# A fourth raw weight buffer, and two tensors moved into the middle stage's zone, in a one-step hybrid decoder layer

## The chip, the cores and the metric

The kernel runs on all eight cores of one Trainium2 chip. Each core takes 256 of the 2048 prompt rows and one of the eight sample requests (4 rows), so it works on N = 260 columns; every core reads all weights itself, and the cores don't talk to each other. The metric is the device time in microseconds of the slowest core.

## The reference

One layer of a decoder, float32 (cut to what matters):

```python
def decoder_layer(x, S0, mem_k, mem_v, lb, ...):
    hn = rmsnorm(x, g_mix)
    zq, zf, zi, zg, zu, zv = split(hn @ w_in)            # 6 blocks of 512 columns
    q, f, k, v = silu(zq), lb + (1 - lb) * sigmoid(zf), (1 - lb) * sigmoid(-zf), zi
    S_new, o = hgrn2_scan(S0, q, k, log(f), v)           # S_t = diag(f_t) S_{t-1} + k_t v_t^T, o_t = S_t^T q_t
    o_hg = rms(o) * hg_norm_g * sigmoid(zg)
    u, vn = gelu(zu), layernorm(gelu(zv), ln_v_g, ln_v_b)
    o_cm = u * (tril(W_s) @ vn + b_s)                    # inside chunks of 128 rows, 4 groups
    x = x + concat([o_hg, o_cm]) @ w_out
    x = x + cross_attention(rmsnorm(x, g_cross), mem_k, mem_v) @ w_co   # 4 heads, 256 memory tokens
    x = x + square(relu(rmsnorm(x, g_mlp) @ w_up)) @ w_down             # 1024 -> 4096 -> 1024
    return x, S_new, vn
# mem_k, mem_v = rmsnorm(mem_prompt, g_mem) @ w_ck, @ w_cv; y = rmsnorm_final(x)
```

A core needs the recurrent state S at its first row; it makes it from all rows ahead of its own (14 chunks of 128 rows), of which it needs zf and zi alone.

## The kernel before

**Arithmetic.** Each float32 operand is split into a rounded part (`hi`) and its remainder (`lo`), and a product is three TensorE passes (lo·hi, hi·lo, hi·hi; `passes`, line 349).

**Weights.** All weights are cut into 128 pairs of 256 x 512 floats (512 KB), in the order in which they are used: pairs 0 to 3 are `ck0`, 4 to 7 `ck1` (memory keys), 8 to 11 `zf`, 12 to 15 `zi`, then `zv`, `zq`, `zu`, `zg`, the output projection, cross attention, and the MLP. A pair n goes through four engines. SP issues its load into raw buffer n % RAW (`weights`, line 242). ACT rounds it to `hi` (`feed`, line 762; line 777, or 774 where the gain is multiplied in). DVE takes raw minus `hi` as `lo` (its own `feed`, line 1111; line 1123 or 1120) and counts the semaphore `w_lo`. PE waits for `w_lo` of the pair. Pairs 8 to 15 go to `res_hi` and `res_lo`, which stay in place for the whole first stage; all others go through a ring of four `hi`/`lo` buffers. A raw buffer is free again when DVE has made `lo` of the pair in it, so SP's load of pair n waits for `w_lo` of pair n - RAW, with RAW = 3.

**Three stages.** At first come the memory keys (`ck0`, `ck1`), and the loading of `zf` and `zi`. Then a loop runs over the 14 chunks of earlier rows (`project`, `projections`, `suffix`, `whole`, `state`): each chunk's x is read transposed (`xr`) and by rows (`xn`), and its q-free part of the recurrence is added up. `zone` is memory that the stages use one after the other; the first zone holds the chunk's buffers and `res_hi`, `res_lo`. The middle stage (second zone) works on the core's own columns: projections, the recurrence within 128-row chunks by 8 levels (`level`, `args`, `decayed`, `keep`), the gating with `ws_t` (spatial weights, lower triangle) and `bs_row`. Third come cross attention and the MLP.

**Order.** Each engine's program is a list written by hand, which it works through strictly in order. SP's queue carries weight pairs, chunk loads (`chunk`, `chunk_rows`) and `mem_again` (memory tokens read a second time) in one list: a load that waits for a raw buffer holds all loads behind it. POOL's queue carries the small constants at the start, `s0s` and `bs_row` behind `own_done`, and the stores. The constants count `consts_in`; 15 of them are waited for by PE, ACT and DVE ahead of `zf`.

Of the kernel before, what the change touches and what calls it, by code (L numbers as in the profile page):

```python
# [25 lines left out]
P = 128  # L26
# [47 lines left out]
        _last = _name  # L74
    PAIRS += len(KS[_name])
RING = 4
RAW = 3


def ring(n):  # L80
# [9 lines left out]
def program(nc, I, O):  # L90
# [24 lines left out]
    with ctx:  # L115
# [4 lines left out]
        ident, ones = sb("ident", [P, P]), sb("ones", [P, P])  # L120
        later, others = sb("later", [P, P], F32R), sb("others", [P, P], F32R)
        block_masks = sb("block_masks", [P, SMALL, B])
        att_blocks = sb("att_blocks", [P, NCH, H, B])
        lb_row, oml_row = sb("lb_row", [P, HW]), sb("oml_row", [P, HW])
        lb_t, oml_t, hgg, lng, lnb = (sb(n, [P, H]) for n in ("lb_t", "oml_t", "hgg", "lng", "lnb"))
        lbp_t = sb("lbp_t", [P, 2, H])
        mem_rstd = sb("mem_rstd", [P, MT])
        g_mix, g_cross, g_mem, g_mlp, g_final = (sb(n, [P, KD]) for n in ("g_mix", "g_cross", "g_mem", "g_mlp", "g_final"))
        ws_t = sb("ws_t", [P, G, P])
        x = sb("x", [P, KD, N])  # L130
        a_hi = sb("a_hi", [P, KD, N], F32R)
        with ExitStack() as y:
# [6 lines left out]
        with ExitStack() as z:  # L139
            xr = sb("xr", [P, 2, KD, P], F32, z)  # L140
            xh, xl = sb("xh", [P, 2, KD, P], F32R, z), sb("xl", [P, 2, KD, P], F32R, z)
            xn = sb("xn", [P, 2, D], F32, z)
            with ExitStack() as y:
                kk, ff = sb("kk", [P, 2, HW], F32, y), sb("ff", [P, 2, HW], F32, y)
                lf_hi, lf_lo = sb("lf_hi", [P, 2, HW], F32R, y), sb("lf_lo", [P, 2, HW], F32R, y)
                kd = sb("kd", [P, 2, HW], F32, y)
                vp = sb("vp", [P, 3, HW], F32, y)
                pss = [sb(f"pss{i}", [P, CH], F32, y) for i in range(5)]
            with ExitStack() as y:
                sq0 = sb("sq0", [P, KD, N], F32, y)  # L150
                mk_out = sb("mk_out", [P, 2, 1024], F32, y)
                tri, tril = sb("tri", [P, P], F32, y), sb("tril", [P, P], F32, y)
            sb("zone_p", [P, 13 * HW + 96], F32, z)
            res_hi = sb("res_hi", [P, 2, KD, 512], F32R, z)
            res_lo = sb("res_lo", [P, 2, KD, 512], F32R, z)

        with ExitStack() as z:
            k_t, b_t, q_t, v_t = (sb(n, [P, H, N], F32, z) for n in ("k_t", "b_t", "q_t", "v_t"))
            lvl = [sb(f"lvl{i}", [P, H, N], F32, z) for i in range(4)]
            vv, gate = sb("vv", [P, H, N], F32, z), sb("gate", [P, H, N], F32, z)  # L160
            s0 = sb("s0", [P, H, P], F32, z)
            att = sb("att", [P, NCH + 1, H, P], F32, z)
            att_s = sb("att_s", [DS, H, DS], F32, z)
            v_tok = sb("v_tok", [P, NCH, HW], F32, z)
            e_last = sb("e_last", [P, H, NCH + 1], F32, z)
            red1 = sb("red1", [P, N], F32, z)

            sb("below_weights", [P, 128], F32, z)
            vs_tok = sb("vs_tok", [DS, HW], F32, z)
            s0s = sb("s0s", [P, H, P], F32, z)  # L170
            u = sb("u", [P, H, N], F32, z)
            qe, o_t = sb("qe", [P, H, N], F32, z), sb("o_t", [P, H, N], F32, z)
            sq1 = sb("sq1", [P, H, N], F32, z)
            vn_tok, vns_tok = sb("vn_tok", [P, NCH, HW], F32, z), sb("vns_tok", [DS, HW], F32, z)
            kd_t = sb("kd_t", [P, H, N], F32, z)
            kd_tok, kds_tok = sb("kd_tok", [P, NCH, HW], F32, z), sb("kds_tok", [DS, HW], F32, z)
            tmp1 = sb("tmp1", [P, H, N], F32, z)
            b_hi, b_lo = sb("b_hi", [P, KD, N], F32R, z), sb("b_lo", [P, KD, N], F32R, z)
            bs_row = sb("bs_row", [P, G, P], F32, z)
            mem_again = sb("mem_again", [P, KD, NM], F32, z)  # L180
            mv_hi, mv_lo = b_hi[:, :, 0:NM], b_lo[:, :, 0:NM]

# [113 lines left out]
        @block.gpsimd  # L296
        def _(pool):
            with nc.allow_non_contiguous_dma(reason="small constants"):
                pool.dma_start(ones[:], I["c_ones"]).then_inc(S("ones_in"), 16)
                for dst, src in ((g_mix[:], I["g_mix"]), (ident[:], I["c_ident"]), (tri[:], I["c_tri"]), (tril[:], I["c_tril"]),  # L300
                                 (block_masks[:], I["c_block_masks"]), (lbp_t[:], I["lb_t"]),
                                 (lb_row[:], I["lb_rows"][0:1, :].broadcast_to([P, HW])),
                                 (oml_row[:], I["lb_rows"][1:2, :].broadcast_to([P, HW])),
                                 (hgg[:], I["hg_norm_g"]), (lng[:], I["ln_v_g"]), (lnb[:], I["ln_v_b"]),
                                 (g_cross[:], I["g_cross"]), (g_mlp[:], I["g_mlp"]), (g_final[:], I["g_final"]),
                                 (ws_t[:], I["w_s_t"])):
                    pool.dma_start(dst, src).then_inc(S("consts_in"), 16)
            for c in range(2):
                pool.wait_ge(S("mk_out_ready"), c + 1)
                pool.dma_start(O["mk"][:, 4 * c:4 * c + 4, :], mk_out[:, c, :].rearrange("p (a m) -> p a m", m=NM)  # L310
                               ).then_inc(S("mk_stored"), 16)

            pool.wait_ge(S("state_ready"), 1)
            nc.gpsimd.memset(att_s[:], 0.0)
            nc.gpsimd.memset(att_blocks[:], 0.0)
            nc.gpsimd.memset(att[:], 0.0).then_inc(S("att_zero"), 1)
            pool.wait_ge(S("own_done"), 2)
            pool.dma_start(s0s[:], I["state"]).then_inc(S("states_in"), 16)
            pool.dma_start(bs_row[:].rearrange("p g t -> p (g t)"), I["b_s"].broadcast_to([P, G * P])).then_inc(S("bias_in"), 16)

            pool.wait_ge(S("vn_ready"), 1)
            pool.dma_start(O["vn"], vv[:, :, OWN:N]).then_inc(S("vn_stored"), 16)

            pool.wait_ge(S("levels_done"), LEVELS)
            pool.wait_ge(S("kd_own_ready"), 1)
            pool.wait_ge(S("qe_ready"), 1)
            pool.wait_ge(S("mk_stored"), 32)

            for dst, src, into, after in ((mk, O["mk"], "keys_in", "o_done"), (kt_s, I["kt_s"], "keys_in", "o_ss"),
                                          (v_s, I["v_s"], "values_in", "wo1_out")):  # L330
                pool.wait_ge(S(after), 1)
                pool.dma_start(dst[:], src).then_inc(S(into), 16)
            pool.wait_ge(S("states_ready"), 2)
            pool.dma_start(O["s"], s0[:]).then_inc(S("s_stored"), 16)
            pool.dma_start(O["ss"], s0s[:]).then_inc(S("s_stored"), 16)
            for c in range(2):
                pool.wait_ge(S("mv_out_ready"), c + 1)
                pool.dma_start(O["mv"][:, :, c * 512:c * 512 + 512], mv[:, :, c * 512:c * 512 + 512]
                               ).then_inc(S("mv_stored"), 16)
            pool.wait_ge(S("s_stored"), 32)  # L340
            pool.wait_ge(S("mv_stored"), 32)
# [3 lines left out]
        def _(pe):  # L345
# [126 lines left out]
                                         stop=(i == CH - 1), skip_group_check=True)  # L472
                m.then_inc(S("state_done"), 1)

            pe.wait_ge(S("consts_in"), 15 * 16)

            pe.wait_ge(S("mk_out_ready"), 1)
            project(0, 0)
# [102 lines left out]
                m = nc.tensor.transpose(ps[0:DS, 6, g * P:g * P + P], vv[:, g, OWN:N], ident[:])  # L581
            m.then_inc(S("vn_transposed"), 1)
            features("zg", 0, a_hi, a_lo, part=range(2, 3))
            pe.wait_ge(S("vn_tok_ready"), 1)
            for c in range(NCH):
                for g in range(G):
# [166 lines left out]
        def _(act):  # L753
# [8 lines left out]
            def feed(upto):  # L762

                for n in range(fed[0], upto):
# [3 lines left out]
                    hi, _ = pair_of(n)  # L768
                    if job_of(n)[0] in SCALED:
                        if n == FIRST["zf"]:  # L770
                            act.wait_ge(S("consts_in"), 15 * 16)
                        p = job_of(n)[1]
                        for k in range(2):
                            m = nc.scalar.activation(hi[:, k, :], w_raw[:, n % RAW, k, :], ACT.Copy,  # L774
                                                     scale=g_mix[:, 2 * p + k:2 * p + k + 1])
                    else:
                        m = nc.scalar.copy(hi, w_raw[:, n % RAW])  # L777
# [329 lines left out]
        def _(dve):  # L1107
# [66 lines left out]
            memory_keys(0)  # L1174
            feed(8)

            dve.wait_ge(S("consts_in"), 15 * 16)
            nc.vector.tensor_tensor(lb_row[:], lb_row[:], oml_row[:], ALU.subtract)
            nc.vector.tensor_tensor(lb_t[:], lbp_t[:, 0, :], lbp_t[:, 1, :], ALU.subtract).then_inc(S("lb_args"), 1)

            nc.vector.tensor_copy(later[:], tri[:])
            nc.vector.tensor_tensor(others[:], ones[:], tri[:], ALU.subtract)
            nc.vector.tensor_tensor(ws_t[:], ws_t[:], tril[:, None, :].to_broadcast([P, G, P]), ALU.mult)

            def x_low(i):
                dve.wait_ge(S("x_high"), i + 1)
# [161 lines left out]
            decayed(3)  # L1348
            decayed(4)
            feed(FIRST["zg"] + 2)  # L1350
            variance(var[:], ps[:, 7, 0:N], HW, "ln_var")
            keep(2)
            scaled(u[:], 0, "w_used", used("zu")[1], "zu_out")
# [17 lines left out]
            nc.vector.tensor_tensor(kd_t[:], kd_t[:], k_t[:], ALU.mult).then_inc(S("kd_own_ready"), 1)  # L1371
            nc.vector.tensor_tensor(qe[:], qe[:], q_t[:], ALU.mult).then_inc(S("qe_ready"), 1)

            dve.wait_ge(S("bias_in"), 16)
            dve.wait_ge(S("mix_done"), 1)
            for c in range(NCH):
                nc.vector.tensor_tensor(tmp1[:, :, c * P:c * P + P], ps[:, 4 + c, :].rearrange("p (g t) -> p g t", t=P), bs_row[:], ALU.add)
# [264 lines left out]
```

## Time and profile before

| what | value |
|---|---|
| median of 2 runs | 676.26 us (665.04 and 687.49) |
| profiled execution | 666.25 us |
| its span (slowest core, core 2) | 664.2 us; the cores have 656.4 to 664.2 us |
| PE busy | 622.5 us (94%) |
| DVE, ACT busy | 377.8 us (57%), 337.1 us (51%) |
| chain that ended last | PE 76%, DVE 8%, DMA 7%, ACT 5%, issue 2% |
| read from HBM | 89.80 MB, 141 GB/s over the span |

The span is what one core's first and last instruction enclose; the execution's own time is 2.05 us longer. A busy share is an average over the stages. In the slices of the profile (16.6 us each) PE is under 90% in the first five, in the twentieth and in the last, so that the first 80 us or so have another limit than most of the rest.

### The profile page before, as it was taken

The numbers are of one execution on the slowest core, as the hardware profiler recorded it, in microseconds if no ns is written. First come the engines' busy times: TensorE is split into PE (matmuls) and PEld (weight loads), VectorE is DVE, ScalarE is ACT, GpSimd is POOL, SyncE is SP. The second block draws the span as 40 slices with busy tenths as digits, with TensorE's granted clock in tenths as the row PEclk, the third lists the DMA queues.
The fourth block names the chain that finished last, engine by engine and source line by source line (L and its number), as shares of the span: only waits on it lengthen the run. The fifth ranks groups of instructions, "written<-read, shape, count | busy, mean of one in ns | idle before, by whom it ended". The sixth has DMA issues, their size and how long they took to land.

```text
span 664.2 us, 10791 instructions; the slowest of 8 cores (656.4 to 664.2 us)
## 1 busy us (share of the span) xinstructions
PE 622.5 (94%) x4600; PEld 570.8 (86%) x4600; DVE 377.8 (57%) x525; ACT 337.1 (51%) x461; POOL 17.5 (3%) x35
## 2 busy tenths in 40 slices
PE   3787799999999999997999999999999999999994
PEld 3775688888788799997989996899999999999994
DVE  2673614354553533986978878325766665544456
ACT  3574725646556447755574555525554545433331
POOL 5000000000000000000000000000000000000000
PEclk9899799999999999997999999979999999999998
DMA  8687522222241200353255553624555656555531
GB/s 228 167 270 229 192 94 96 65 93 95 64 159 41 86 1 10 126 153 129 66 176 203 193 172 114 221 96 128 187 162 182 199 167 214 188 176 182 186 96 64
DMA packets 26494, 94.18 MB, mean 142 GB/s; under 512 B 3360, under 2 KB 4416, under 8 KB 25808
## 3 DMA queue, kind: packets, MB, share of 16 engines
q1 hardware_dynamic: 24416, 86.03, 40.1%
q0 software_dynamic: 2032, 7.47, 3.3%
q8 instruction: 36, 0.59, 0.4%
q14 instruction: 10, 0.08, 0.0%
HBM read 89.80 MB, written 3.69 MB: 141 GB/s over the span
## 4 chain that ended last, share of the span: by engine, by line
PE 76%; DVE 8%; DMA 7%; ACT 5%; issue 2%; DVEq 0%; SPq 0%; ACTq 0%
PE ps L349 66%; DMA w_raw<-in_w_all 7%; DVE w_lo L1123 2%; PE ps L471 2%; PE ps L711 1%; ACT w_hi L777 1%; PE ps L672 1%; PE ps L700 1%; DVE res_lo L1120 1%; ACT res_hi L774 1%; PE ps L538 1%; ACT L758 1%; ACT kk L856 1%; DVE ff L1218 1%; PE ps L454 1%
## 5 line engine op out<-in xcount | busy, mean ns | idle before, releaser
L1123 DVE TENSOR_TENSOR w_lo<-w_raw,w_hi 128x1024 fp32r<-128x1024 f32 x104 | 124.9, 1222 | 92.4 <-ACT w_hi L777 92.2
L349 PE MATMUL ps<-a_lo,w_hi 128*128 128x260 f32 (+1 forms) x512 | 148.9, 291 | 16.2 <-DVE w_lo L1123 13.7
L777 ACT CAST w_hi<-w_raw 128x1024 fp32r<-128x1024 f32 x104 | 106.8, 1047 | 98.8 <-PE ps L349 62.9
L349 PE MATMUL ps<-a_hi,w_lo 128*128 128x260 f32 (+1 forms) x512 | 147.2, 288 | 0.0
L349 PE MATMUL ps<-a_hi,w_hi 128*128 128x260 f32 (+1 forms) x512 | 146.6, 286 | 0.0
L349 PEld LDWEIGHTS ps<-a_lo,w_hi 128*128 128x128 f32 x512 | 98.9, 193 | 17.9 <-DVE w_lo L1123 14.1
L349 PE MATMUL ps<-res_lo,xh 128*128 128x512 f32 x224 | 91.3, 407 | 10.1 <-DVE res_lo L1120 6.5
L349 PEld LDWEIGHTS ps<-a_hi,w_lo 128*128 128x128 f32 x512 | 99.0, 193 | 0.1
L349 PEld LDWEIGHTS ps<-a_hi,w_hi 128*128 128x128 f32 x512 | 99.0, 193 | 0.0
L349 PE MATMUL ps<-res_hi,xh 128*128 128x512 f32 x224 | 90.0, 402 | 0.0
L349 PE MATMUL ps<-res_hi,xl 128*128 128x512 f32 x224 | 89.8, 401 | 0.0
L349 PE MATMUL ps<-h_hi,w_hi 128*128 128x260 f32 x256 | 72.3, 282 | 0.0
L349 PE MATMUL ps<-h_lo,w_hi 128*128 128x260 f32 x256 | 72.3, 282 | 0.0
L349 PE MATMUL ps<-h_hi,w_lo 128*128 128x260 f32 x256 | 72.3, 282 | 0.0
L349 PEld LDWEIGHTS ps<-res_lo,xh 128*128 128x128 f32 x224 | 43.2, 193 | 21.8 <-DVE res_lo L1120 8.1
L349 PEld LDWEIGHTS ps<-res_hi,xh 128*128 128x128 f32 x224 | 43.1, 192 | 10.3
L349 PEld LDWEIGHTS ps<-res_hi,xl 128*128 128x128 f32 x224 | 43.3, 193 | 9.8
L349 PEld LDWEIGHTS ps<-h_hi,w_lo 128*128 128x128 f32 x256 | 48.2, 188 | 0.0
L349 PEld LDWEIGHTS ps<-h_lo,w_hi 128*128 128x128 f32 x256 | 48.2, 188 | 0.0
L349 PEld LDWEIGHTS ps<-h_hi,w_hi 128*128 128x128 f32 x256 | 48.2, 188 | 0.0
L877 ACT ACTIVATE kd<-ps 128x512 f32<-128x512 f32 x14 | 8.4, 598 | 59.4 <-PE ps L455 59.4
L349 PE MATMUL ps<-b_lo,w_hi 128*128 128x260 f32 x128 | 36.7, 287 | 1.0 <-DVE w_lo L1123 1.0
(285 smaller groups left out, 986.4 us busy)
## 6 DMA issues: line engine op xcount, KB each, us to landing
w_raw<-in_w_all SPq DMA_DIRECT2D x128, 512.0 KB, 4.4
xr<-in_x_pre_t SPq DMA_DIRECT2D x14, 512.0 KB, 4.4
xn<-in_x_pre SPq DMA_DIRECT2D x14, 512.0 KB, 4.4
x<-in_x_own_t SPq DMA_DIRECT2D x1, 1040.0 KB, 6.8
x<-in_mem_t SPq DMA_DIRECT2D x4, 256.0 KB, 9.4
out_mk<-mk_out POOLq DMA_DIRECT2D x2, 512.0 KB, 6.4
mem_again<-in_mem_t SPq DMA_DIRECT2D x1, 1024.0 KB, 6.7
mk<-out_mk POOLq DMA_DIRECT2D x1, 1024.0 KB, 9.1
```

Source lines behind the costliest of these rows:

```text
L349: m = nc.tensor.matmul(out, l, r, start=first and i == 0, stop=last and i == 2)
L454: nc.tensor.matmul(ps[:, 5, :], later[:], lf_lo[:, i % 2, :], start=(i == 0), stop=False, skip_group_check=True)
L471: m = nc.tensor.matmul(ps[:, 7, c], kd[:, i % 2, c], vp[:, i % 3, c], start=(i == 0 and h == 0), stop=(i == CH - 1), skip_group_check=True)
L538: m = nc.tensor.matmul(ps[out, 4 + l % 3, a * n:a * n + n], keys[:, h, first:first + B], queries[:, h, cols], start=True, stop=True)
L672: m = nc.tensor.matmul(ps[out, 4 - 4 * half + c, a * NM:a * NM + NM], q8[:, 2 * h + d, cols], keys[:, 2 * h + d, :], start=(d == 0), stop= ...
L700: m = nc.tensor.matmul(ps[:, 7, i * DS:i * DS + DS], v_s[:, t, i * P:i * P + P], p_ts[:, h * MT + t, :], start=(t == 0), stop=(t == MT - 1))
L711: m = nc.tensor.matmul(ps[:, ca_bank(h), d * OWN:d * OWN + OWN], mv[:, t, c], p_t[:, h * MT + t, :], start=(t == 0), stop=(t == MT - 1))
L758: nc.scalar.preload_act_table_set(name)
L774: m = nc.scalar.activation(hi[:, k, :], w_raw[:, n % RAW, k, :], ACT.Copy, scale=g_mix[:, 2 * p + k:2 * p + k + 1])
L777: m = nc.scalar.copy(hi, w_raw[:, n % RAW])
L877: nc.scalar.activation(kd[:, i % 2, :], ps[:, 5, :], ACT.Exp).then_inc(S("e_ready"), 1)
L1123: m = nc.vector.tensor_tensor(lo, raw, hi.bitcast(F32), ALU.subtract)
```

## The change

`RAW` becomes 4: pairs are loaded into four raw buffers in turn, and SP's load of pair n waits for `w_lo` of pair n - 4. In the first block of SP's list, which puts one weight pair behind each quarter of the memory tokens, four pairs instead of three go out without a wait. To make room, two tensors leave the memory that all stages share. `att_blocks` (the small attention blocks, 1 KB per partition) takes the place of a filler in the middle stage's zone; it is zeroed by POOL at the same point as before. `ws_t` (2 KB per partition) lies in the same zone, so it can't be read at the start any more: its DMA goes from the end of POOL's constants to a point behind `own_done`, between `s0s` and `bs_row`; its triangle mask `lower` (before: `tril`, in the first zone) stays in place; and DVE's multiplication of the two goes from the list ahead of the first chunk to a point behind `feed(FIRST["zg"] + 2)`. `bias_in` now counts two DMAs, `consts_in` 14 instead of 15, and PE waits for the new `ws_ready` ahead of the gating.

```diff
-RAW = 3
+RAW = 4
...
-        att_blocks = sb("att_blocks", [P, NCH, H, B])
+        lower = sb("lower", [P, P])
...
-        ws_t = sb("ws_t", [P, G, P])
...
-                tri, tril = sb("tri", [P, P], F32, y), sb("tril", [P, P], F32, y)
+                tri = sb("tri", [P, P], F32, y)
...
-            sb("below_weights", [P, 128], F32, z)
+            att_blocks = sb("att_blocks", [P, NCH, H, B], F32, z)
...
             bs_row = sb("bs_row", [P, G, P], F32, z)
+            ws_t = sb("ws_t", [P, G, P], F32, z)
...
-                                  (g_cross[:], I["g_cross"]), (g_mlp[:], I["g_mlp"]), (g_final[:], I["g_final"]),
-                                 (ws_t[:], I["w_s_t"])):
+                                 (g_cross[:], I["g_cross"]), (g_mlp[:], I["g_mlp"]), (g_final[:], I["g_final"])):
                     pool.dma_start(dst, src).then_inc(S("consts_in"), 16)
...
             pool.dma_start(s0s[:], I["state"]).then_inc(S("states_in"), 16)
+            pool.dma_start(ws_t[:], I["w_s_t"]).then_inc(S("bias_in"), 16)
             pool.dma_start(bs_row[:].rearrange("p g t -> p (g t)"), I["b_s"].broadcast_to([P, G * P])).then_inc(S("bias_in"), 16)
...
-            pe.wait_ge(S("consts_in"), 15 * 16)
+            pe.wait_ge(S("consts_in"), 14 * 16)
...
             features("zg", 0, a_hi, a_lo, part=range(2, 3))
+            pe.wait_ge(S("ws_ready"), 1)
             pe.wait_ge(S("vn_tok_ready"), 1)
...
-            nc.vector.tensor_tensor(ws_t[:], ws_t[:], tril[:, None, :].to_broadcast([P, G, P]), ALU.mult)
...
             feed(FIRST["zg"] + 2)
+            dve.wait_ge(S("bias_in"), 32)
+            nc.vector.tensor_tensor(ws_t[:], ws_t[:], lower[:, None, :].to_broadcast([P, G, P]), ALU.mult).then_inc(S("ws_ready"), 1)
             variance(var[:], ps[:, 7, 0:N], HW, "ln_var")
...
-            dve.wait_ge(S("bias_in"), 16)
+            dve.wait_ge(S("bias_in"), 32)
```

SP's list at the start of the program, before (`w_raw` is a weight pair, `x` a quarter of the memory tokens, `xr` and `xn` the two readings of a chunk):

```order
L263 DMA x<-in_mem_t 128x2x256
L246 DMA w_raw<-in_w_all 128x1024 [waits w_lo] x5
L252 DMA xr<-in_x_pre_t 128x1024
L246 DMA w_raw<-in_w_all 128x1024 [waits w_lo] x4
L252 DMA xr<-in_x_pre_t 128x1024
L246 DMA w_raw<-in_w_all 128x1024 [waits w_lo] x2
L258 DMA xn<-in_x_pre 128x1024 x2
L246 DMA w_raw<-in_w_all 128x1024 [waits w_lo] x2
```

The same place of the changed kernel:

```order
L263 DMA x<-in_mem_t 128x2x256
L246 DMA w_raw<-in_w_all 128x1024
L246 DMA w_raw<-in_w_all 128x1024 [waits w_lo] x4
L252 DMA xr<-in_x_pre_t 128x1024
L246 DMA w_raw<-in_w_all 128x1024 [waits w_lo] x4
L252 DMA xr<-in_x_pre_t 128x1024
L246 DMA w_raw<-in_w_all 128x1024 [waits w_lo] x2
L258 DMA xn<-in_x_pre 128x1024 x2
L246 DMA w_raw<-in_w_all 128x1024 [waits w_lo] x2
```

Pair 3 no longer waits; the sequence of the loads is the same, and each later load of a pair waits for the `w_lo` that one pair less has counted.

DVE's list in the middle stage, before (the last `lo` of `zg`'s first two pairs, the variance of the layer norm, `keep`, the eviction of `zu`):

```order
L1120 SCALAR_TENSOR_TENSOR w_lo<-w_raw,g_mix,w_hi 128x512
L1150 TENSOR_SCALAR var<-ps 128x260 [waits sum_done]
L1316 COPY_PREDICATED att_blocks<-block_masks,ps 128x256 [waits att_kept,levels_done]
L1266 TENSOR_TENSOR u<-ps,rb 128x1040 [waits w_used]
L1316 COPY_PREDICATED att_blocks<-block_masks,ps 128x256 [waits att_kept,levels_done] x2
```

The same place of the changed kernel:

```order
L1121 SCALAR_TENSOR_TENSOR w_lo<-w_raw,g_mix,w_hi 128x512
L1352 TENSOR_TENSOR ws_t<-ws_t,lower 128x512 [waits bias_in]
L1151 TENSOR_SCALAR var<-ps 128x260 [waits sum_done]
L1316 COPY_PREDICATED att_blocks<-block_masks,ps 128x256 [waits att_kept,levels_done]
L1266 TENSOR_TENSOR u<-ps,rb 128x1040 [waits w_used]
L1316 COPY_PREDICATED att_blocks<-block_masks,ps 128x256 [waits att_kept,levels_done] x2
```

The mask multiplication has come in between, with a wait for the two DMAs of `bias_in`; line numbers behind it are one or two higher.

## Rows read from the trace of the kernel before

**Rows 1.** First part of the page: busy time of each engine.

```profile
PE 622.5 (94%) x4600; PEld 570.8 (86%) x4600; DVE 377.8 (57%) x525; ACT 337.1 (51%) x461; POOL 17.5 (3%) x35
```

**Rows 2.** PE's waits in the first 90 us: us in total, times, longest.

```profile
PE ps L349 <- DVE w_lo L1123: 13.7, 3, 10.4
PE ps L349 <- DVE res_lo L1120: 6.5, 3, 3.0
PE ps L349 <- ACT vp L869: 3.6, 1, 3.6
```

**Rows 3.** The same view of the whole span.

```profile
PE ps L349 <- DVE w_lo L1123: 14.7, 4, 10.4
```

**Rows 4.** Stretches (core 2): length, busy us, granted clock, DMA share, GB/s.

```profile
10.00:20.00 10.00, 8.31 (x53) 8.11 (x54) 4.45 (x7) 3.00 (x4) 0.00 (x0) 1.00 0.90 266
20.00:30.00 10.00, 7.91 (x52) 7.57 (x50) 6.77 (x9) 5.66 (x6) 0.00 (x0) 0.83 0.43 136
30.00:40.00 10.00, 9.56 (x81) 9.57 (x82) 8.18 (x15) 5.22 (x7) 0.55 (x1) 1.00 0.95 272
28.61:63.14 34.53, 28.71 (x167) 24.67 (x165) 20.77 (x31) 17.57 (x24) 1.09 (x2) 0.95 0.87 251
434.00:441.00 7.00, 7.00 (x24) 6.01 (x24) 1.42 (x2) 1.13 (x2) 0.08 (x1) 0.51 0.40 138
```

**Rows 5.** Timeline of SP: start, us (of a merged row, first to last).

```profile
10.35 18.59 SPq L246 DMA_DIRECT2D w_raw<-in_w_all  x5
...
28.61 0.33 SPq L246 DMA_DIRECT2D w_raw<-in_w_all  x1
```

**Rows 6.** Timeline of DVE, first stage: `lo` of pairs 3, 4 and 5, 6.

```profile
23.22 1.22 DVE L1123 TENSOR_TENSOR w_lo<-w_raw,w_hi 128x1024 fp32r<-128x1024 f32 x1 [0.94 <-ACT w_hi L777]
...
27.36 2.35 DVE L1123 TENSOR_TENSOR w_lo<-w_raw,w_hi 128x1024 fp32r<-128x1024 f32 x2
...
32.86 1.22 DVE L1123 TENSOR_TENSOR w_lo<-w_raw,w_hi 128x1024 fp32r<-128x1024 f32 x1
```

**Rows 7.** Chain that ended last, in order of time: start, us, what.

```profile
53.74 9.40 DMA w_raw<-in_w_all
...
66.00 1.67 PE ps L349 x6
...
76.80 14.05 PE ps L349 x48
...
105.63 11.15 PE ps L349 x48
```

**Rows 8.** Timeline of PE: first matmul of `ck1`, first of the chunk projections.

```profile
30.44 0.39 PE L349 MATMUL ps<-a_lo,w_hi 128*128 128x256 f32 x1 [0.52 <-DVE var L1150]
...
41.85 0.40 PE L349 MATMUL ps<-res_lo,xh 128*128 128x512 f32 x1
```

**Rows 9.** DMA issues of the first 60 us: size, us to landing.

```profile
ws_t<-in_w_s_t POOLq DMA_DIRECT2D x1, 256.0 KB, 10.4
```

**Rows 10.** Timelines of DVE and POOL around the moved work.

```profile
38.06 0.68 DVE L1183 TENSOR_TENSOR ws_t<-ws_t,tril 128x512 f32<-128x512 f32 x1
...
303.22 0.43 DVE L1150 TENSOR_SCALAR var<-ps 128x260 f32<-128x260 f32 x1 [1.42 <-PE ps L399]
...
288.27 0.55 POOL L319 DMA_DIRECT2D bs_row<-in_b_s  x1
```

**Rows 11.** Cores 0 and 4: their chains around 304 us.

```profile
304.07 4.27 issue
...
301.72 4.29 issue
```

**Rows 12.** Cores 0 and 4: us of `mem_again` from issue to landing.

```profile
DMA to landing us min/median/max: 8.4/8.4/8.4
...
DMA to landing us min/median/max: 5.9/5.9/5.9
```

**Rows 13.** Cores: us from first to last instruction, mean granted clock.

```profile
core 5: 663.1 us, clock 0.980
```

More of the change, by code:

```diff
@@ L299, in _ @@
                 pool.dma_start(ones[:], I["c_ones"]).then_inc(S("ones_in"), 16)
-                for dst, src in ((g_mix[:], I["g_mix"]), (ident[:], I["c_ident"]), (tri[:], I["c_tri"]), (tril[:], I["c_tril"]),
+                for dst, src in ((g_mix[:], I["g_mix"]), (ident[:], I["c_ident"]), (tri[:], I["c_tri"]), (lower[:], I["c_tril"]),
                                  (block_masks[:], I["c_block_masks"]), (lbp_t[:], I["lb_t"]),
@@ L770, in feed @@
                         if n == FIRST["zf"]:
-                            act.wait_ge(S("consts_in"), 15 * 16)
+                            act.wait_ge(S("consts_in"), 14 * 16)
                         p = job_of(n)[1]
@@ L1175, in _ @@
             feed(8)
-            dve.wait_ge(S("consts_in"), 15 * 16)
+            dve.wait_ge(S("consts_in"), 14 * 16)
             nc.vector.tensor_tensor(lb_row[:], lb_row[:], oml_row[:], ALU.subtract)
```

## The prediction

> **What bounds the kernel now.** I read the page's busy times first, then PE's waits, first of the start and then of the whole span, then the stretches, and last the timelines of SP and DVE where the waits lie. PE is busy for 622.5 of 664.2 us [rows 1], so 41.7 us are all that any change off PE can win. In the first 90 us PE waits 13.7 us for `w_lo` and 6.5 us for `res_lo` [rows 2]. Of the 13.7 us, 10.4 are the one wait for the very first pair; so 3.3 + 6.5 = 9.8 us are waits for later weights. In the whole span the sum for `w_lo` is 14.7 us [rows 3]: behind the start PE waits for weights for 1.0 us in all. A fourth raw buffer can pay at the start, and nowhere else.
>
> There the DMA engines are the limit, but not throughout: their share is 0.90 from 10 to 20 us, 0.43 from 20 to 30, and 0.95 from 30 to 40 [rows 4]. The hole has its reason in SP's list. Five weight loads (pairs 3 to 7) are merged into one row that begins at 10.35 us; the last of them, pair 7, goes out at 28.61 us [rows 5]. DVE ends `lo` of pair 4 at 27.36 + 1.22 = 28.58 us [rows 6]: pair 7 was held until a raw buffer came free, and the first chunk and all later pairs stood behind it.
>
> What the loads cost is read from the chain. The load of pair 15, the last of the first stage, takes 9.40 us from 53.74 us and lands at 63.14 us; PE runs the six matmuls that its last quarter needs from 66.00 to 67.67 us, and starts the next chunk at 76.80 us [rows 7]. The 9.13 us between are evictions, gates and logarithms of the first two chunks on ACT and DVE, which begin when those matmuls end; the change doesn't touch them. From 76.80 us on PE is hardly ever idle. So what pair 15 lands earlier, the kernel ends earlier, as long as PE has done its other work by then.
>
> **The change part by part.** The sum is made against the profiled execution, 666.25 us, core 2. The median of 676.26 us is the middle of two runs, 665.04 and 687.49 us: the profiled one is 1.2 us above the lower and 10.0 us below the median, and the forecast is for an execution like the profiled one.
>
> *Pair 3 goes out without a wait*, right behind the last memory tokens instead of at 10.35 us. At most this is worth PE's two waits before `ck0` ends, 3.3 us; at least nothing. I take nothing: the DMA share is 0.90 there [rows 4], and the loads in front of it in SP's list are the same.
>
> *`ws_t` leaves the start.* Its 256 KB [rows 9] are 0.26 MB, at 266 GB/s [rows 4] 1.0 us of all engines. Between 0 and 1.0 us I take 0.9, the share of the time in which the engines were busy. `lo` of pair 3, which ends at 23.22 + 1.22 = 24.44 us [rows 6], then ends at 23.5 us.
>
> *Each load waits for one `lo` fewer.* Pair 7 now goes out when `lo` of pair 3 is made: 23.5 instead of 28.6 us, 5.0 us earlier, with the first chunk right behind. From that issue to the landing of pair 15 it takes 34.53 us now, at a share of 0.87 [rows 4]. If the new queue were no better from there on, this would stay: 0 us. If the engines were always busy, 34.53 x 0.87 = 30.0 us would do: 4.5 us less. At the 0.95 of the stretch 30 to 40 it would be 31.6 us, 2.9 us less. I take 1.0 us, near the lower end, because one hole is not SP's making: the load of pair 10 will wait for `lo` of pair 6, which ends at 32.86 + 1.22 = 34.08 us [rows 6], behind PE's sums for the memory norm and the Newton steps on DVE, and comes earlier by the 0.9 us alone, at 33.2 us. Pairs 7, 8, 9 and the first chunk (2.1 MB, 7.7 us at 272 GB/s) will have landed by about then. So pair 15 lands 5.0 + 1.0 = 6.0 us earlier, at 57.1 us.
>
> The stretch from 28.61 to 63.14 us moved 251 GB/s at a share of 0.87, so about 288 GB/s with all engines busy. The Trainium skill, "DMA: Bandwidth & Descriptors", section Specifications, gives about 358 GB/s as the HBM limit of one core. By that figure the same 8.7 MB would take some 24 us, an estimate, and the loads would stop binding; the row is far below it in every stretch read here, with eight cores reading at once, and I keep to the row.
>
> *Does PE allow it?* `ck1` starts at 30.44 us and the chunk projections at 41.85 us [rows 8], without a wait in between. Up to the point that is 67.67 us now PE then has three projections of 24 matmuls; 48 take 11.15 us [rows 7], so 16.7 us: 58.6 us, or 57.7 us with the 0.9. That is 10.0 us earlier than now and the most that the start can give. 6.0 us are within it.
>
> *The middle stage.* The mask multiplication is 0.68 us of DVE [rows 10]. At the old place it lies beside loads that bind, so nothing comes of it (at most 0.7 us). At the new place DVE idles for 1.42 us until PE's sums let the variance start at 303.22 us [rows 10]; 0.68 us fit, so it costs nothing, and 0.7 us if that cover is gone. Its new wait is for two DMAs. They are issued behind 288 us, where `bs_row` goes out now [rows 10], with `ws_t` in that place and `bs_row` 0.55 us behind. Even with the 10.4 us that `ws_t` took in the crowded start [rows 9] they land by 299.3 us, before DVE gets there at 301.8 us. PE's wait for `ws_ready` comes later still. `att_blocks` is zeroed by the same instruction as before, and the wait for 14 constants instead of 15 was over anyway when DVE used `ws_t` at 38.06 us: 0. `mem_again` goes out earlier, since pair 31 ahead of it waits for one `lo` fewer; it is used in the third stage: 0.
>
> Sum: 5.0 + 1.0 + 0 = 6.0 us, so 666.25 - 6.0 = 660.2 us. Core 5 has 663.1 us [rows 13], runs the same program and must win 4.9 us not to set the time; I assume that it does.
>
> **The rivals.** *The loads stop binding.* With the engines always busy from 23.5 us on, pair 15 lands 5.0 + 4.5 = 9.5 us earlier, just inside PE's 10.0: 656.7 us. For it speaks the 0.95 at 272 GB/s from 30 to 40 us; against it the hole before pair 10, and that all cores fill the same hole at the same time. The skill's 358 GB/s would lead here.
>
> *The transfers are hidden anyway.* If the rate is what binds, loads issued earlier only lie longer in the queue, as pair 15 does with 9.40 us; then only `ws_t`'s bytes count: 665.3 us. For it speaks the share of 0.87 over 34.53 us; against it the 0.43 from 20 to 30 us, 5.7 us of engines that had nothing to do.
>
> *A second stall goes with it.* Around 304 us PE stands still for 4.27 us, with no releaser that the profile shows [rows 11], while `mem_again` is on its way. If that load is the reason, its earlier issue wins another 4.3 us: 655.9 us. Against it: the stall is 4.27 us on core 0 and 4.29 us on core 4 [rows 11], though `mem_again` took 8.4 us on the one and 5.9 us on the other [rows 12]. By the skill's rule (same page, section on queues, rings and completion order) each DMA engine takes turns between queues packet by packet, so that one long load doesn't hold up another queue; the equal stalls agree.
>
> *Slower: `ws_t` lands late.* DVE would stand before the mask multiplication, and behind it the variance, the eviction of `zu` and PE's projections of `zg`. There are 0.7 us of slack, so each us behind 302.5 us costs one. It takes a landing at 308.5 us, 20 us behind the issue, to eat the 6.0 us; at 310 us the kernel takes 667.8 us. Nothing shown is near that.
>
> **How the numbers follow.** Forecast 0.60, loads stop binding 0.20, hidden anyway 0.12, second stall 0.05, late `ws_t` 0.03. The forecast's own range is a win of 3 to 7.9 us (5.0 + 2.9): 658.3 to 663.3 us. From 434 to 441 us TensorE had a granted clock of 0.51, the lower of 2.4 and 1.2 GHz, without having waited before [rows 4]; that cost 3.4 us, and such stretches may be one more or one fewer. So the range goes from the second case less half of it, 656.7 - 1.7 = 655.0 us, to the third and all of it, 665.3 + 3.4 = 668.7 us. 2% (about what a measurement of this kernel can tell from no change) are 13.3 us. More than that is won only if the second and the fourth case come together, or if a size is badly off: 0.06. Slower by so much needs `ws_t` to land over 20 us too late, or something not seen here: 0.03. Within 2%: 0.91.
>
> **What would show it.** Pair 7 issued at about 23.5 us; the DMA share of 20 to 30 us well above 0.43; pair 15 landing near 57 us; PE's waits for `res_lo` down from 6.5 us, and its next chunk at about 71 us instead of 76.80; the mask multiplication before 303 us without a wait; the 4.3 us stall still there; nothing new behind 80 us. I am wrong if pair 7 is early and pair 15 isn't (then the rate binds), if pair 15 lands before 54 us (then PE binds), or if the time behind 76.80 us changes by more than one stretch of low clock.

## The result, and the profile after

| what | before | after |
|---|---|---|
| median of 10 and of 11 runs on one chip | 666.43 us | 660.80 us |
| ratio after/before, 95% interval | | 0.992 (0.991 to 0.994) |
| profiled execution | 666.25 us | 660.58 us |
| span of core 2, the slowest in both | 664.2 us | 658.5 us |
| spans of the eight cores | 656.4 to 664.2, mean 660.4 us | 648.7 to 658.5, mean 654.3 us |

The change wins 0.8%, 5.2 us (0.0078 x 666.4). Forecast were 660.2 us, and the total is met. Its parts are not, as the rest of the text shows. Executions in which cores had a granted clock of 0.81 for tens of microseconds are left out of the ratios; two profiles below have such cores, and nothing is read of these cores in m3_start_undone (0 and 1) and of what comes after 343 us in after_again.

From the page: busy times, the packets that carry instructions, and the chain that ended last by engine.

```profile
PE 622.1 (94%) x4600; PEld 570.6 (87%) x4600; DVE 377.7 (57%) x525; ACT 336.5 (51%) x461; POOL 17.5 (3%) x35
q8 instruction: 36, 0.59, 0.4%
PE 83%; DVE 6%; DMA 4%; ACT 4%; issue 1%; SPq 1%; DVEq 0%; ACTq 0%
```

All engines do what they did in [rows 1]; DMA has gone from 7% of the chain to 4%. PE's waits in the first 90 us (us in total, times, longest):

```profile
PE ps L349 <- DVE w_lo L1124: 13.7, 3, 10.4
PE ps L349 <- ACT vp L870: 3.3, 1, 3.3
PE ps L349 <- DVE res_lo L1121: 3.1, 1, 3.1
```

Against [rows 2] it is the wait for `res_lo` that has changed, from 6.5 to 3.1 us. The stretches of core 2 (columns as in [rows 4]; the last goes from the issue of pair 7 to the landing of pair 15):

```profile
10.00:20.00 10.00, 8.63 (x52) 8.44 (x53) 4.54 (x7) 3.92 (x6) 0.00 (x0) 1.00 1.01 303
20.00:30.00 10.00, 7.64 (x51) 7.38 (x50) 6.57 (x8) 5.66 (x6) 0.00 (x0) 0.83 0.67 198
30.00:40.00 10.00, 9.48 (x82) 9.40 (x81) 8.65 (x16) 8.68 (x13) 0.55 (x1) 1.00 0.87 210
40.00:50.00 10.00, 9.51 (x50) 7.38 (x49) 6.75 (x9) 5.26 (x8) 0.54 (x1) 1.00 0.96 277
24.91:59.48 34.57, 31.55 (x186) 27.54 (x186) 23.02 (x33) 19.70 (x27) 1.09 (x2) 0.95 0.90 248
```

The hole of 20 to 30 us is half filled (0.43 to 0.67). But the stretch from pair 7 to pair 15 takes 34.57 us, where it took 34.53 [rows 4]. SP's timeline shows when each load went out:

```profile
7.77 17.47 SPq L246 DMA_DIRECT2D w_raw<-in_w_all  x5
...
29.04 8.09 SPq L246 DMA_DIRECT2D w_raw<-in_w_all  x4
...
40.27 1.65 SPq L246 DMA_DIRECT2D w_raw<-in_w_all  x2
41.97 1.16 SPq L258 DMA_DIRECT2D xn<-in_x_pre  x2
45.03 2.10 SPq L246 DMA_DIRECT2D w_raw<-in_w_all  x2
```

Pair 3 goes out at 7.77 us instead of 10.35 [rows 5]; the last of that row, pair 7, at 7.77 + 17.47 - 0.33 = 24.91 us instead of 28.61. Pairs 14 and 15 go out at 45.03 and 46.80 us, behind `xn` of two chunks, 1 MB (at 49.40 and 53.74 us before, behind the same megabyte). DVE's `lo` at the same places (pairs 3, 6, 8 with 9, and 11):

```profile
23.66 1.22 DVE L1124 TENSOR_TENSOR w_lo<-w_raw,w_hi 128x1024 fp32r<-128x1024 f32 x1 [1.18 <-ACT w_hi L778]
...
33.29 1.22 DVE L1124 TENSOR_TENSOR w_lo<-w_raw,w_hi 128x1024 fp32r<-128x1024 f32 x1
...
38.84 2.73 DVE L1121 SCALAR_TENSOR_TENSOR res_lo<-w_raw,g_mix,res_hi 128x512 fp32r<-128x512 f32 x4
...
45.36 1.41 DVE L1121 SCALAR_TENSOR_TENSOR res_lo<-w_raw,g_mix,res_hi 128x512 fp32r<-128x512 f32 x2 [0.35 <-ACT res_hi L775]
```

`lo` of pair 3 ends at 24.88 us, no earlier than before [rows 6]. Pair 15 waits for `lo` of pair 11, which ends at 46.77 us. The chain of core 2 (start, us, what):

```profile
45.03 12.72 DMA w_raw<-in_w_all
...
60.61 5.50 PE ps L349 x12
...
75.23 12.98 PE ps L349 x48
```

The load in the chain is now pair 14, and it takes 12.72 us; pair 15 lands at 59.48 us, 3.7 us earlier than in [rows 7]. PE's next chunk begins at 75.23 us instead of 76.80. Core 2 thus wins 1.6 us up to there and 4.1 us behind it (658.5 - 75.23 = 583.3 us, before 664.2 - 76.80 = 587.4). Over the eight cores the next chunk starts at 71.3 us in the mean instead of 75.4, and what lies behind it takes 583.0 instead of 585.0 us.

Where the time behind it was won is seen on cores 0, 4 and 2, in their chains around 300 us (the stall of [rows 11] lies in the nineteenth slice of the page before, 299 to 316 us):

```profile
299.69 2.60 issue
...
299.83 2.68 issue
...
302.77 1.79 issue
```

The stall of [rows 11], 4.27 and 4.29 us on cores 0 and 4, has 2.60 and 2.68 us, and on core 2 it went from 4.27 to 1.79 us. The granted clock of core 2 in the 20 us around it, of before and then of after:

```profile
300.00:320.00 20.00, 15.73 (x307) 15.12 (x306) 13.66 (x27) 9.50 (x14) 0.73 (x1) 0.83 0.34 115
```

```profile
297.00:317.00 20.00, 18.21 (x334) 17.62 (x333) 16.85 (x32) 12.44 (x18) 0.73 (x1) 0.91 0.30 92
```

By estimate the clock lost (1 - 0.83) x 20 = 3.4 us before and (1 - 0.91) x 20 = 1.8 us after: on this core PE came back at the lower of its two levels (1.2 GHz) after the stall, and for half as long when the stall was shorter. With 4.27 - 1.79 = 2.5 us of the stall itself these 1.6 us are the 4.1 us that core 2 won there. The middle stage's own edits lie as foreseen:

```profile
299.03 0.68 DVE L1352 TENSOR_TENSOR ws_t<-ws_t,lower 128x512 f32<-128x512 f32 x1
300.53 0.43 DVE L1151 TENSOR_SCALAR var<-ps 128x260 f32<-128x260 f32 x1 [0.82 <-PE ps L399]
```

```profile
289.45 0.43 SPq L288 DMA_DIRECT2D mem_again<-in_mem_t  x1
```

The mask multiplication waits for nothing, and its 0.68 us came out of DVE's idle time ahead of the variance (1.42 us in [rows 10], 0.82 now). `mem_again` goes out at 289.45 us and has landed 10.1 us later, ahead of the stall; before, it went out at 300.88 us and was in flight in the stall.

### The profile page after: what moved, and what is told of

It is laid out like the page before. It is cut to its first block, busy times and chain, and to the rows that moved or that the text cites. A ratio compares the mean times of both kernels' runs of the same rounds, so it can differ in the third digit from the quotient of the medians.

```text
span 658.5 us, 10792 instructions; the slowest of 8 cores (648.7 to 658.5 us)
## 1 busy us (share of the span) xinstructions
PE 622.1 (94%) x4600; PEld 570.6 (87%) x4600; DVE 377.7 (57%) x525; ACT 336.5 (51%) x461; POOL 17.5 (3%) x35
## 4 chain that ended last, share of the span: by engine, by line
PE 83%; DVE 6%; DMA 4%; ACT 4%; issue 1%; SPq 1%; DVEq 0%; ACTq 0%
PE ps L349 71%; DMA w_raw<-in_w_all 4%; PE ps L673 2%; PE ps L471 2%; PE ps L712 1%; PE ps L701 1%; PE ps L538 1%; ACT L759 1%; ACT kk L857 1%; DVE ff L1218 1%; DVE w_lo L1124 1%; PE ps L454 1%; SPq L246 1%; DVE ff L1217 1%; ACT w_hi L778 0%
## 6 DMA issues: line engine op xcount, KB each, us to landing
mem_again<-in_mem_t SPq DMA_DIRECT2D x1, 1024.0 KB, 10.1
```

## The experiments

Means over the eight cores of each kernel's profile (m3: over cores 2 to 7). "PE, first stage" is the time from PE's first chunk projection to its next chunk (41.85 to 76.80 us in [rows 7, 8]); it leaves out how fast the very first loads came in, which differs by 2 us between executions. "Stall" is the longest issue row of each core's chain from 288 to 315 us.

| kernel | pair 15 issued, landed | PE, first stage | stall, lowest to highest | ratio to before (95%) |
|---|---|---|---|---|
| before | 53.2, 60.8 | 32.8 | 3.8 to 4.4 | 1 |
| before_again | 53.1, 59.9 | 30.7 | 3.9 to 4.5 | |
| after | 46.7, 57.3 | 28.9 | 1.8 to 3.0 | 0.992 (0.991 to 0.994) |
| after_again | 46.4, 57.3 | 29.0 | 1.6 to 2.9 | |
| m1_moves_only | 51.6, 58.7 | 31.2 | 4.0 to 4.8 | 0.998 (0.995 to 1.000) |
| m2_mem_again_held | 46.1, 57.3 | 29.4 | 3.9 to 5.9 | 0.995 (0.993 to 0.997) |
| m3_start_undone | 51.2, 58.4 | 31.3 | 1.5 to 3.2 | 0.997 (0.993 to 1.000) |
| m5_quiet_stall | 46.3, 56.1 | 28.2 | 1.5 to 2.0 | 0.989 (0.986 to 0.991) |
| m6_rows_behind, m6b | 45.3, 52.5; 46.0, 53.4 | 26.4; 26.6 | 1.5 to 3.5 | 0.990 (0.987 to 0.993) |
| m8_half_bytes | 45.9, 54.3 | 26.8 | 1.8 to 3.8 | 0.989 (0.981 to 0.996) |
| m10_before_quiet | 52.3, 59.2 | 31.5 | 1.6 to 2.4 | 0.997 (0.994 to 1.000) |
| m11_before_rows | 52.0, 56.6 | 30.0 | 4.0 to 4.7 | 0.997 (0.995 to 0.999) |
| m9_both | 45.7, 52.9 | 26.4 | 1.5 to 2.1 | 0.988 (0.985 to 0.992) |

**Only the tensors moved.** The changed kernel with three raw buffers.

```diff
-RAW = 4
+RAW = 3
```

> The changed kernel with three raw buffers: ws_t and att_blocks are moved, nothing else. Theory (the buffer alone is the gain, at the start and through the earlier mem_again): pair 7 goes out when lo of pair 4 is made, about 4 us behind lo of pair 3, as before; mem_again goes out behind lo of pair 28; PE's stall in the fourth level is 3.8 to 4.4 us on the eight cores as before; time within 1 us of the kernel before. Rival (the bytes of ws_t out of the start are worth their 0.9 us): lo of pair 3 ends about 0.9 us earlier in the mean over the cores (before: 24.7 us) and the time falls by 0.9 us.

The stall is that of before, pair 7 again goes out with `lo` of pair 4 (28.0 us in the mean), and pair 15 goes out at about the time of the other kernels with three buffers. What is left of the gain is 0.2%, with an interval from nothing to 0.5%: the buffer makes most of the gain. Whether the moves add a little stays open. `lo` of pair 3 ended at 23.8 us in the mean, 0.9 us earlier than in before, as the rival has it; but it ended at 25.4, 23.9 and 23.5 us in before_again, m10_before_quiet and m11_before_rows, in which `ws_t` is still read at the start, so 0.9 us can't be told from the differences between executions.

**`mem_again` held back.** Four buffers, but `mem_again` waits as if there were three.

```diff
             sp.wait_ge(S("own_done"), 2)
+            sp.wait_ge(S("w_lo"), FIRST["zg"] + 1)
             sp.dma_start(mem_again[:], I["mem_t"]).then_inc(S("mem_again_in"), 16)
```

> The changed kernel, in which SP holds mem_again until lo of pair 28 is made, as the kernel before did. Theory (mem_again in flight delays what PE's stall in the fourth level waits for): the stall is back at 3.8 to 4.4 us instead of 1.8 to 3.0, the start stays as in the changed kernel, and the time is about 2 us above the changed kernel's 660.8. Rival (the stall is shorter for another reason, for example a shifted program): the stall stays at 1.8 to 3.0 us and the time at 660.8.

The start is that of after, and the stall is back, longer than in before: there `mem_again` and pair 32 were in flight in it, and now pair 33 is too. The chain of core 0:

```profile
297.89 5.88 issue
```

The gain falls to 0.48%, 3.2 us (1.9 to 4.4): that is the start alone, or a little less than it, since the stall is 0.6 us longer than in before in the mean.

**The start undone.** Four buffers, but pairs 3 to 15 wait as with three.

```diff
-                    if n >= RAW:
+                    if n >= RAW or n == 3:
...
-                        sp.wait_ge(S("w_lo"), n - RAW + 1)
+                        sp.wait_ge(S("w_lo"), n - RAW + 1 + (n < FIRST["zv"]))
```

> The changed kernel, in which the loads of pairs 3 to 15 wait as with three buffers; from pair 16 on they wait as with four. Theory: the first 80 us are those of the kernel before (PE's second chunk pair starts at 71 to 79 us on the cores, mean 75.4), the stall in the fourth level is 1.8 to 3.0 us, and the time is about 2 us below the kernel before. Rival (all of the gain is made in the start): time as before, 0 +- 1 us.

PE's first stage is as long as before (31.3 us), the stall as short as after. The gain is 0.34%, 2.3 us, with an interval from nothing to 4.5 us: that is the stall and what it does to the clock, alone. 3.2 + 2.3 = 5.5 us, and the whole change has 5.2; the intervals are too wide to show more than that the two parts are of like size.

**Nothing large in flight at the stall.** Four buffers, and the loads behind `mem_again` wait for `lo` of pair 30.

```diff
             sp.dma_start(mem_again[:], I["mem_t"]).then_inc(S("mem_again_in"), 16)
+            sp.wait_ge(S("w_lo"), FIRST["zg"] + 3)
             weights(FIRST["woc0"], PAIRS)
```

> The changed kernel, in which SP holds pairs 32 and 33 (and all behind) until lo of pair 30 is made, so that no large load runs while PE is in its stall in the fourth level. Theory (the stall is a fetch that lies behind whatever is in flight): the stall falls below the 1.8 to 3.0 us of the changed kernel, to about 1 to 2 us, and the time by up to 1 us to about 660. Rival (only mem_again mattered, or what is left has a fixed length): the stall stays at 1.8 to 3.0 us and the time at 660.8. Should the later pairs come too late, PE would wait for w_lo of pairs 32 to 35 near 335 us, which it does not now.

The stall has 1.5 to 2.0 us on all cores, and the ratio is 0.989, where after has 0.992. That is more than the 1 us expected, but the two were measured on two chips and their intervals touch; of the stall itself 0.8 us went, from 2.4 to 1.65 us in the mean.

**The same in the kernel before**, with `mem_again` held too.

```diff
             sp.wait_ge(S("own_done"), 2)
+            sp.wait_ge(S("w_lo"), FIRST["zg"] + 3)
             sp.dma_start(mem_again[:], I["mem_t"]).then_inc(S("mem_again_in"), 16)
```

> The kernel before, with three raw buffers, in which SP holds mem_again and the loads behind it until DVE has made lo of the third pair of zg (pair 30). The start is that of the kernel before. If large loads in flight lengthen PE's stall at about 304 us, it goes from 3.8 to 4.5 us down to 1.5 to 2.0 us and the ratio to the kernel before is about 0.9965 (2.3 us), a little lower where a stretch of low clock goes with it. If the stall has nothing to do with the loads, it keeps its length and the ratio is 1.000. Over 1.000 if the held loads come too late for the output projection.

One line without any buffer takes the stall from 3.8 to 4.5 us down to 1.6 to 2.4 us and wins 0.33% (0.03 to 0.64%). What the DMA queues carried on core 0 within the stall, in before (304.07 to 308.34 us):

```profile
DMA packets 242, 1.22 MB, mean 285 GB/s; under 512 B 31, under 2 KB 31, under 8 KB 158
q1 hardware_dynamic: 240, 1.19, 68.1%
q8 instruction: 1, 0.02, 1.4%
```

and in m10_before_quiet (300.84 to 302.52 us):

```profile
DMA packets 0, 0.00 MB, mean 0 GB/s; under 512 B 0, under 2 KB 0, under 8 KB 0
```

Before, 1.19 MB of loads went through the engines while PE stood, and one packet of queue 8, `instruction`. That this queue is PE's follows from the count: 4600 matmuls and 4600 weight loads are 9,200 instructions, and there are 36 packets of 16 KB, 256 instructions in each.

What PE waits for in the stall is such a packet. In all 110 records of cores that are read here (fourteen profiles), PE stopped ahead of the same instruction, with 3,722 of the 9,200 behind it; the packet took about 1.0 us (0.9 to 1.6), and PE resumed 1.1 to 1.6 us behind its end. What differs is when the packet starts: 1.4 to 3.7 us after the stall began where `mem_again` was in flight (before, before_again, m1, m2, m11), 0.65 us ahead of it to 0.65 us behind it in after and after_again, and 0.1 to 0.9 us ahead of it in m5_quiet_stall and m10_before_quiet. Ahead of the stall PE runs through very short matmuls, 126 of 32 columns in 1.33 us (core 0, before, ahead of and behind the stall):

```profile
301.72 1.33 PE L538 MATMUL ps<-lvl 128*32 128x32 f32 x126
...
308.35 0.41 PE L538 MATMUL ps<-lvl 128*32 128x32 f32 x17 [4.27 <-issue]
```

With their weight loads these 126 are 252 instructions, a packet's worth in 1.33 us, and the next packet is late. The Trainium skill, "Runtime: NRT & Kernel Launch", section Instruction fetch mechanics, has PE's instructions come by a DMA queue of their own in blocks of 16 KiB or 256 instructions, and the cost of a block boundary mostly hidden. The packets' size agrees; here one boundary is not hidden, and costs 1.5 to 2.4 us with no large load in flight and up to 5.9 us with loads in the queues.

**Both kernels once more.** For the start, on one chip with m6_rows_behind and m8_half_bytes.

> The kernel before once more, profiled on one chip with the next three, since the times of the start differ by some us from execution to execution. From the first profile: means over the eight cores of 60.8 us for the landing of pair 15, 75.4 us for PE's next chunk, a stall of 3.8 to 4.4 us at about 304 us.

> The changed kernel once more, on the same chip. From its first profile: pair 15 lands at 57.3 us in the mean, PE's next chunk starts at 71.3 us, the stall at about 300 us has 1.8 to 3.0 us. If the start is worth 4 us and the stall 1.5 to 2.5 us, both differences to the kernel before come again; if one of them was chance of one execution, it doesn't.

Both differences come again, that of the start with 30.7 - 29.0 = 1.7 us of PE's first stage instead of 3.9 us; PE's next chunk starts at 73.8 and 71.2 us. The three kernels with three buffers and the old order of loads give 30.7 to 32.8 us for PE's first stage, those with four 28.2 to 29.4.

**The chunks' rows behind pair 15.** The changed kernel; `xn` of two chunks, 1 MB, leaves its place ahead of pair 14.

```diff
-            weights(FIRST["zi"], FIRST["zi"] + 2)
+            weights(FIRST["zi"], FIRST["zv"])
             chunk_rows(0)
             chunk_rows(1)
-            weights(FIRST["zi"] + 2, FIRST["zv"])
```

> The changed kernel with the row loads xn of the first two chunks (1 MB together) moved behind pair 15 in SP's list. If the bytes ahead of pair 15 bind, it lands 1.05 MB / 288 GB/s = 3.6 us earlier than in the changed kernel (about 53.7 us in the mean), and PE's next chunk comes as much earlier as PE's own work lets it, 1.5 to 2.8 us: ratio to the kernel before about 0.989. If the loads wait for raw buffers (ACT, DVE) and not for bytes, pair 15 lands at 57 us as before and the ratio stays at 0.992. Slower, at 0.995 or above, if the chunks' rows then come too late for the sums of squares.

> The changed kernel with xn of the first two chunks behind pair 15, once more for its interval, beside the other three: 655 to 657 us, ratio 0.985 to 0.989, pair 15 landing at 52 to 53 us in the mean, PE's next chunk about 26.4 us behind the first chunk projection.

Pair 15 goes out about as in after and lands 4 to 5 us earlier; from issue to landing it takes 7.2 us and not 10.6. PE's first stage has 26.4 and 26.6 us, and the chain of the first run shows that no load is left in it behind 25 us:

```profile
29.90 2.27 DVE w_lo L1123 x2
...
32.57 28.44 PE ps L348 x168
...
70.13 5.08 PE ps L348 x14
```

From 32.57 to 61.01 us PE works without a wait: now PE binds the start. m6b_rows_behind, measured beside before on one chip, has 0.990; the interval covers the 0.992 of after, so the gain over after is seen in the profiles and not shown in the time.

**The same in the kernel before**, three buffers.

> The kernel before, with three raw buffers, with the row loads xn of the first two chunks behind pair 15. If the bytes queued ahead of pair 15 set its landing, it lands up to 3.6 us earlier than the 60 to 61 us of the kernel before, PE's next chunk comes 2 to 3.6 us earlier, and the ratio is 0.995 to 0.997. If with three buffers only the wait for a raw buffer (pair 15 goes out at about 53 us) sets it, the landing moves by less than 1 us and the ratio is 0.999 to 1.000.

It gets 0.27%: pair 15 lands at 56.6 us instead of 59.2 to 60.8 (before, before_again, m10), and PE's first stage wins some 1.5 us. With three buffers both the issue of pair 15 (52.0 us) and the bytes ahead of it bind.

The flight of pair 15 can now be read over four kernels: 7.5 and 6.8 us with three buffers, 10.6 with four, and without `xn` ahead of it 4.7 and 7.2 us. `xn` is worth 2.1 to 3.4 us of it, and the fourth buffer adds 2.5 to 3.8 us, with `xn` and without. While pair 15 was in flight, the DMA engines were busy for 0.98 of the time before and 0.99 after, and moved 2.2 MB before and 3.4 MB after (means over the cores; 0.5 MB of the 3.4 is a store of the memory keys). The fourth buffer issues loads sooner, and the engines, busy as they are, don't move them sooner by as much.

**Half the bytes.** The changed kernel; of pairs 8 to 15 only the first 128 of 256 rows are read, and the other half of the raw buffer holds an earlier pair's numbers.

> The changed kernel with only the first half of each of pairs 8 to 15 (zf, zi) read, 2.1 MB less in all; the second half of each raw buffer keeps an earlier pair's numbers, so that work is done on wrong weights with the same instructions. If bytes bind, pair 15 lands up to 7.3 us earlier (about 50 us in the mean), PE's waits for res_lo go, and the next chunk starts where PE alone allows it, about 26 us behind the first chunk projection: 68.4 us in the mean, 2.8 us earlier, ratio 0.988. If the raw buffers bind (ACT and DVE), pair 15 lands at most 1 to 2 us earlier and the ratio stays at about 0.991.

Neither theory is met: pair 15 lands 3 us earlier, not 7.3 and not 1 to 2. Its issue hardly moves (45.9 us), so `lo` of pair 11 is not late for want of bytes. PE's first stage ends near its floor all the same. The DMA engines got less done per busy time (core 2, 40 to 46 us, share 0.88 at 163 GB/s; after has 0.96 at 259), so that half the bytes did not mean half the time; what a full-rate load of half the size would do is left open.

**Both together.** Four buffers, `xn` behind pair 15, and the loads from pair 32 on held.

> The changed kernel with both edits: xn of the first two chunks behind pair 15, and the loads from pair 32 on held until lo of pair 30. If the two gains are apart and add up, PE's next chunk starts about 26.4 us behind the first chunk projection, the stall is 1.5 to 2.0 us, and the kernel takes 652 to 654 us, ratio 0.982 to 0.985. If the one takes the other's place, 655 to 657 us, ratio 0.987 or above.

The start is at its floor and the stall at 1.5 to 2.1 us, but the time is 0.988, no better than either edit alone within the intervals; one execution (653.4 us) lay in the 652 to 654 us of the sum. Part of it may have gone into a further wait, as PE's waits of its slowest core show (core 5, 80 to 650 us):

```profile
PE ps L538 <- issue: 3.0, 2, 1.8
```

There are two such waits now, the second of 1.1 us at 318 us, when the held loads are in flight. Four more cores wait there for 1.1 to 1.5 us; the profile puts that down to DVE's `lvl`, but on them too PE resumed 1.3 to 1.6 us behind the end of an instruction packet. In m6b no core waits there for more than 0.5 us. In m5_quiet_stall, which holds the same loads, none does either, and in m10_before_quiet cores 0 and 2 have such a wait of 1.5 and 1.2 us; what brings it about is open. On this chip m9_both took 653.4 to 658.1 us, before 661.7 to 667.0 us; it, m5_quiet_stall and m6b are all faster than before, and their order among themselves is open.

## Why the prediction was right and wrong

**The time was right, two of its parts were not.** The forecast of 6.0 us was to come from the start alone, since a fourth buffer "can pay at the start, and nowhere else". The start gave about 3.2 us (m2_mem_again_held), the stall around 300 us the other 2 us or so (m3_start_undone, m10_before_quiet). Two errors of opposite sign met, and that the total came out is luck. One of the prediction's own signs of being wrong came: behind PE's next chunk core 2 won 4.1 us, more than the 3.4 us of one stretch of low clock.

**Pair 3 without a wait, 0 us: right.** It went out 2.6 us earlier and landed at 22.56 us instead of 22.12.

**`ws_t` out of the start, 0.9 us: not found in the changed kernel.** `lo` of pair 3 ends at 24.88 us. The engines had a share of 1.01 from 10 to 20 us instead of 0.90, at 303 instead of 266 GB/s: what `ws_t` left was filled, most likely by the loads that now go out earlier, pair 3 first. The lower bound of the term was the right end here; by itself (m1_moves_only) it may be worth its 0.9 us, which the runs can't tell from nothing.

**Pair 7 5.0 us earlier: the mechanism was right.** It goes out as soon as `lo` of pair 3 is there, on core 2 at 24.91 instead of 28.61 us and in the mean at 24.9 instead of 28.9 us. The 4.1 us between the `lo` of pairs 3 and 4 came whole; the 0.9 that was missing is `ws_t`'s.

**The stretch to pair 15 1.0 us shorter: wrong, it is no shorter (34.53 before, 34.57 after; in the mean 31.9 and 32.4).** The argument saw one hole that SP doesn't make, the wait of pair 10 for `lo` of pair 6, and set its issue at 33.2 us. It came at 34.5 us, since DVE's `lo` of pair 6 ended at 34.51 us. More of that kind followed: pair 12 waited for `lo` of pair 8 (40.24 us), pair 15 for that of pair 11 (46.77 us). And a step was missing: pair 15 went out 6.5 us earlier in the mean, but it took 10.6 instead of 7.5 us to land, since more bytes were in flight with it (3.4 instead of 2.2 MB). That is what the rival "the transfers are hidden anyway" said of all of the gain, loads that only lie longer in the queue; it took 3.1 of the 6.5 us. The megabyte of `xn` ahead of pair 14 is not the reason, as it stood there before too; but moving it gives about as much back (m6_rows_behind).

**PE's limit, 10.0 us: right as a bound.** It puts PE's first stage at 58.6 + 9.13 - 41.85 = 25.9 us, and 26.1 us is the lowest on a core of m6_rows_behind. With `xn` away PE's first stage falls from about 31.5 (before, before_again, m1, m10) to 26.5 us and no load is left in the chain behind 25 us. The most that the start can give is thus 5 us in the mean; the 10.0 us were counted on core 2, whose first stage of 35.0 us was the longest of the eight. The rival "the loads stop binding" comes true only with `xn` moved as well.

**PE's next chunk at about 71 us: wrong.** The forecast was for core 2, from 76.80 us, and there it came at 75.23 us: pair 15 landed 3.7 us earlier, but PE stood at the lower clock (granted 0.50) from 59.6 to 66.4 us, during and behind its wait of 3.1 us for `res_lo`. In the mean the chunk came 4.1 us earlier, at 71.3 instead of 75.4 us; that this is the forecast's figure is chance.

**The middle stage.** The mask multiplication was costed right at 0. `mem_again` earlier, 0, "it is used in the third stage", was wrong: it looked at who uses the data, and not at what else is under way while the data move.

**"The 4.3 us stall still there": wrong.** The rival with 0.05 had the right cause and the wrong size: the load made the stall longer by about 2 us and not by all 4.27. The argument against it was that cores 0 and 4 had the same stall with 8.4 and 5.9 us of `mem_again`. Both had that load in flight, so the comparison could not tell; the time that it took is no measure of how long the instruction packet was held. The rule of the Trainium skill that was put beside it ("DMA: Bandwidth & Descriptors", section Queues, rings and completion order) has the engines take turns between queues, packet by packet. The instruction packet itself took 1.0 us in either case, but it began some 2 us later where loads were in flight. The turns are what the page states; that a long load therefore holds nothing up was concluded from it, and m2_mem_again_held and m10_before_quiet contradict that conclusion. No run shows at which point of its way it was held.

**The HBM figure.** From 46 to 54 us core 2 of after reached 320 GB/s at a share of 1.02, above the 288 GB/s worked out from before. Core 0 of after had 405 GB/s from 51 to 59 us at a share of 1.02, while core 1 had 229. The Trainium skill, "DMA: Bandwidth & Descriptors", section Specifications, has about 358 GB/s as the HBM limit of one core. Core 0 was above it in those 8 us, and core 2 well below it from pair 7 to pair 15 (248 GB/s). The sum hung on neither.

## What to carry to other kernels

A further buffer moves issues earlier by about one consumer step (here pair 7 went out at 24.9 us, when pair 6 had gone out before, at 24.7). Look next at whether the DMA engines can move the bytes sooner: here they couldn't, and half of the gain went into a longer flight. What is queued ahead of the load that matters and is needed later (here 1 MB) can then be put behind it at no cost. A stall of an engine that the profile calls "issue" next to a burst of very short instructions can be a wait for instructions: see which large loads are in flight then, and keep them away. A right total proves no part of a sum: each needs its own run.

## What was not expected of the hardware

PE's instruction packets of 16 KB come later when loads are in flight: in the same burst of 32-column matmuls PE stood still for 1.5 to 2.4 us with no large load in flight, 3.8 to 4.8 us with `mem_again` and pair 32, and up to 5.9 us with pair 33 beside them. A longer stall also goes with more time at the lower clock: the cores ran at half clock for 5.1 and 6.0 us in the mean from 285 to 330 us in the two profiles of before, 2.6 and 3.4 us in those of after, and 1.3 us in m5_quiet_stall; half of that is time lost, an estimate.
